# Decoder step with 32 experts: a stage for half of the next expert's down weights, and h made one tile a round

## The chip, the cores and the metric

One core of a Trainium2 chip runs the whole kernel. The metric is the device time of one execution in microseconds (us); lower is better. TensorE (PE) multiplies, VectorE (DVE), ScalarE (ACT) and GpSimd (POOL) do the elementwise work, SyncE (SP) issues nearly all weight transfers, and 16 DMA engines carry them from HBM.

## What is computed

One decoder layer on 256 prompt tokens and 64 sample tokens (8 sequences of 8), all in float32, with D = 1024:

```python
h = layer_norm(ALPHA * x + gate1 * (merged @ w_o), ln1_g, ln1_b)
v = h * (1 + scale2) + shift2
# for each of 32 experts e, on the tokens whose top 4 hold it:
up = x_e @ w_up[e] + b_up[e]                      # 1024 -> 2048
glu, lin = min(up[:, :D], 7), clip(up[:, D:], -7, 7)
f_e = (glu * sigmoid(1.702 * glu) * (lin + 1)) @ w_down[e] + b_down[e]
y = layer_norm(ALPHA * h + gate2 * sum_of_gated(f_e), ln2_g, ln2_b)
```

Ahead of it stand the conditioning vectors, a convolution and a pooling branch, which give `merged`. The experts' weights are 12 MB each, 384 MB in all, and each is read once.

## The kernel before

**Memory.** The ring has six slots of 2 MB ([128, 4096] float32). An expert fills it exactly: four up chunks (c = 0 to 3, 2 MB each, slots 0, 4, 2, 3) and four down chunks (c = 4 to 7, 1 MB each, two in slot 5 and two in slot 1). The buffer `front` holds, one after the other and beside each other, the activations of the first part, then V (columns 0 to 3071), the raw b_up rows and later norm 1's gain and offset (3072 to 5119), and in the end the four rows of the tail (gate2 for prompt and samples, ln2_g, ln2_b, 0 to 4095).

**Stages.** The first part (up to about 250 us) streams w_ada, w_in, w_out and w_o through the ring. Then the tokens are routed, and a table is made: the expert of each round, the number of rounds done before each expert, and their sum G. A round takes up to 64 of an expert's tokens; an expert with more has a second round on the same weights. V is split into three bf16 parts (`v_part_ready` counts nine pieces), from which later rounds gather their rows.

**A round on TensorE** (L882 to L938): bias; the up products of chunks 0 to 3 (L899), between them the combines of the round before (L875, onto the token rows) and `token_rows` (L863); the gather of the next round's rows (L800); the last combine; transposes of the activations (L924) and of the next rows (L809); the down products of chunks 4 to 7 (L933). When a chunk has been read, `expert_used[c]` is raised; the last up chunk and the last down chunk raise `bank_full` of their PSUM bank instead.

**SyncE** (L462 to L478) sends expert 0's chunks as soon as their slots are free. Then, for every further expert and in the order 0 to 7, it waits until the expert before has used the chunk in all its rounds, and sends it. Issues leave in this order only: a wait holds up all that follow.

**VectorE** in a round (L1374 to L1412): the low part of the last result (L1356), the one-hots of the next round (L1305), the sums into Y (L1370), the token mask and gate (L1401, L1403), and, when the up products are there, clamp and activation (L1388 to L1397) on which the transposes wait.

**GpSimd** (L536 to L565) subtracts the parts of V, loads norm 1's two rows, makes h of the three tiles with three operations each (L549, L551, L553), sends the loads of the tail rows (L556 to L561), and does nothing until the end.

Of the kernel before, what the change touches and what calls it, by code (L numbers as in the profile page):

```python
# [12 lines left out]
ALU = mybir.AluOpType  # L13
# [3 lines left out]
P = 128  # L17
D = 1024
# [10 lines left out]
E = 32  # L29
# [17 lines left out]
CH = 4096  # L47
UP_CHUNKS, DOWN_CHUNKS = 4, 4
EXPERT_CHUNKS = UP_CHUNKS + DOWN_CHUNKS
# [7 lines left out]
HIGH_SLOT = (2, 3)  # L57
ROW_SLOT = (5, 1)
EXPERT_SLOT = (0, 4, 2, 3, 5, 1)
IN_ORDER = (1, 2, 0, 3, 4, 5, 6, 7)  # L60


# [16 lines left out]
B_UP, B_X, B_DOWN, B_T, B_XT, B_C = (0, 1), 4, 2, 3, 5, (6, 7)  # L79
# [7 lines left out]
PARTS = tuple((t, q) for q in range(3) for t in TILE_ORDER)  # L87
# [13 lines left out]
def front_uses(bank):  # L101
    return len(in_bank(bank))


def program(nc, a, o):
    ctx = ExitStack()
    with ctx:
# [3 lines left out]
        def sem(name):  # L111
            return ctx.enter_context(nc.semaphore(name))
# [3 lines left out]
        ring = sb("ring", [P, RING, CH])  # L116
        front = sb("front", [P, 18720])
# [3 lines left out]
        small = sb("small", [P, 700])  # L121
        table = sb("table", [1, 192], I32)
# [62 lines left out]

        V = region(front, 0, 3, D)
        b_up_rows = region(front, 3072, 2 * D)
        norm1_rows = region(front, 3072, 2, D)
        b_up_parts = region(front, 5120, D).bitcast(BF16)
        v_T = region(front, 8292, KC, NT)  # L190

# [20 lines left out]

        onehot_T = nc.alloc_sbuf_tensor_at("onehot_T", [P, 3 * P], F32R, offset=start + 4 * (RING * CH + 6664))
        O_parts = nc.alloc_sbuf_tensor_at("O_parts", [P, 2, 512], F32R, offset=start + 4 * (RING * CH + 11368))
        w_pool = region(small, 160, 4, P)
        w_router = region(small, 160, KC, E)
        b_router = region(small, 672 - 256, E)
# [24 lines left out]
        bank_full = [sem(f"bank_full{b}") for b in range(8)]  # L242
# [2 lines left out]
        chunk_used = [sem(f"chunk_used{s}") for s in range(RING)]  # L245
        expert_landed = [sem(f"expert_landed{c}") for c in range(EXPERT_CHUNKS)]
        expert_used = [sem(f"expert_used{c}") for c in range(EXPERT_CHUNKS)]
        const_landed = sem("const_landed")
        tables_landed = sem("tables_landed")
        rows_landed = sem("rows_landed")  # L250
# [16 lines left out]
        v_part_ready = sem("v_part_ready")  # L267
# [18 lines left out]
        norm1_again = sem("norm1_again")  # L286
        h_step = sem("h_step")
        h_ready = sem("h_ready")
# [16 lines left out]
        onehot_ready = sem("onehot_ready")  # L305
# [61 lines left out]
        def _(sp):  # L367
# [86 lines left out]
            def expert_chunk(c, e):  # L454

                if c < UP_CHUNKS:
                    src = a["w_up"][0].rearrange("e (k p b) m -> p e k (b m)", k=UP_CHUNKS, p=P)[:, e, c]
                else:
                    src = a["w_down"][0].rearrange("e (m p b) n -> p e m (b n)", m=DOWN_CHUNKS, p=P)[:, e, c - UP_CHUNKS]
                sp.dma_start(expert_chunk_at(c), src).then_inc(expert_landed[c], 16)  # L460
# [7 lines left out]
                expert_chunk(c, 0)  # L468
            sp.wait_ge(table_ready, 1)
            ends_with = {UP_CHUNKS - 1: B_UP[1], EXPERT_CHUNKS - 1: B_DOWN}  # L470
            with sp.Fori(1, E) as e:
                rounds_done = sp.value_load(table[0:1, bass.ds(e + 127, 1)], min_val=1, max_val=52)
                for c in range(EXPERT_CHUNKS):
                    if c in ends_with:
                        sp.wait_ge(bank_full[ends_with[c]], rounds_done + front_uses(ends_with[c]))
                    else:
                        sp.wait_ge(expert_used[c], rounds_done)
                    expert_chunk(c, e)  # L478


        @block.gpsimd
        def _(pool):
# [46 lines left out]
            pool.memset(onehot_T[:, :].bitcast(F32), 0.0).then_inc(cleared, 1)  # L529
            pool.wait_ge(rank_rows_ready, 1)  # L530
            pool.memset(Y, 0.0).then_inc(cleared, 1)

            pool.wait_ge(bank_full[B_X], front_uses(B_X) + 1)
            pool.wait_ge(route_ready, 1)
            pool.wait_ge(O_low_ready, 2)
            for t, q in RESTS:  # L536
                r = ROWS[t]
# [1 line left out]
                pool.tensor_tensor(V[0:r, t, :], V[0:r, t, :], v_parts[0:r, PART_AT[t][q], :], ALU.subtract).then_inc(v_rest_ready, 1)  # L539

            pool.wait_ge(b_up_ready, 1)
            pool.dma_start(norm1_rows[:, 0, :], a["ln1_g"][0].partition_broadcast(P)).then_inc(norm1_again, 16)
            pool.dma_start(norm1_rows[:, 1, :], a["ln1_b"][0].partition_broadcast(P)).then_inc(norm1_again, 16)
            pool.wait_ge(norm1_again, 32)
            for i, t in enumerate(TILE_ORDER):
                r = ROWS[t]
                row = hx[0:r, t, :]
                pool.wait_ge(row_normed, i + 1)
                pool.tensor_tensor(row, row, norm1_rows[0:r, 0, :], ALU.mult).then_inc(h_step, 1)  # L549
                pool.wait_ge(h_step, 2 * i + 1)  # L550
                pool.tensor_tensor(row, row, norm1_rows[0:r, 1, :], ALU.add).then_inc(h_step, 1)  # L551
                pool.wait_ge(h_step, 2 * i + 2)
                pool.tensor_scalar(row, row, ALPHA, 1.0, ALU.mult, ALU.mult).then_inc(h_ready, 1)  # L553
            pool.wait_ge(v_part_ready, len(PARTS))
            pool.wait_ge(h_ready, 3)
            pool.dma_start(tail_rows[:, 0:D], mod_rows[0, 5 * D:].partition_broadcast(P)).then_inc(tail_landed, 16)  # L556
            for s in range(NSEQ):
                pool.dma_start(tail_rows[TSEQ * s:TSEQ * (s + 1), D:2 * D],
# [1 line left out]
            pool.dma_start(tail_rows[:, 2 * D:3 * D], a["ln2_g"][0].partition_broadcast(P)).then_inc(tail_landed, 16)  # L560
            pool.dma_start(tail_rows[:, 3 * D:], a["ln2_b"][0].partition_broadcast(P)).then_inc(tail_landed, 16)  # L561

            pool.wait_ge(table_ready, 1)
            G = pool.value_load(table[0:1, 159:160], min_val=1, max_val=52)
            pool.wait_ge(tail_landed, 16 * (3 + NSEQ))  # L565
            pool.wait_ge(onehot_ready, G + 1)
# [1 line left out]
            for i, t in enumerate((1, 2)):  # L568
                r = ROWS[t]
# [7 lines left out]
            for t in range(2):  # L577
                row = out_rows[:, t, :]
# [12 lines left out]
        def _(pe):  # L591
# [290 lines left out]
            with pe.Fori(0, G) as g:  # L882
                e = pe.value_load(table[0:1, bass.ds(g, 1)], min_val=0, max_val=E - 1)
                for j in range(2):
                    b = B_UP[j]
# [28 lines left out]
                c = UP_CHUNKS - 1  # L914
# [12 lines left out]
                pe.wait_ge(actT_ready, g + 1)  # L927
                for m in range(DOWN_CHUNKS):
                    j, hh = divmod(m, 2)
                    pe.wait_ge(expert_landed[UP_CHUNKS + m], e * 16 + 16)  # L930
                    for b in range(2):
                        for h in range(2):
                            last = mm(bank[B_DOWN][64 * h:64 * h + 64, :], act_T[:, 2 * j + b, 64 * hh:64 * hh + 64],  # L933
                                      expert_chunk_at(UP_CHUNKS + m)[:, b * 1024 + h * 512:b * 1024 + (h + 1) * 512],
                                      start=m == 0 and b == 0, stop=m == DOWN_CHUNKS - 1 and b == 1)
                    if m < DOWN_CHUNKS - 1:
# [556 lines left out]
```

## Time and profile before

| | us |
|---|---|
| time, median of 3 runs | 1293.86 (1293.81 to 1295.07) |
| the profiled execution: time | 1293.17 |
| the profiled execution: span, first to last instruction | 1291.3 |
| PE busy | 1202.0 (93%) |
| DVE busy | 564.5 (44%) |
| ACT busy | 255.9 (20%) |
| POOL busy | 161.3 (12%) |
| DMA, mean over the span | 361 GB/s |

A row of a timeline or of the chain gives the start in us from the span's start and the duration in us; "x16" counts merged instructions. In groups by line the numbers behind the bar are busy us, the mean of one in ns, and idle us before them with what released the engine. L899 is line 899 of the kernel before. A MATMUL's duration overlaps its neighbours', so TensorE's pace is read from the chain.

### The profile page before, as it was taken

To read this page: it belongs to the slowest core of one execution; us is meant where nothing else is said; L and a number is where in the kernel's file an instruction comes from. 1 tells how busy PE (TensorE), PEld (TensorE's weight loads), DVE (VectorE), ACT (ScalarE), POOL (GpSimd) and SP (SyncE) were. 2 spreads that over 40 slices of the span, in tenths; PEclk is the share of its full clock that TensorE was granted. 3 is DMA by queue.
4 is the path that set the end of the run, shared out by engine and by line. 5 is a ranking of instruction groups with operands and counts; after the bars stand their busy time and mean duration, and the time that the engine had idled before them with its cause. 6 is when DMAs were issued, how large, how long until landed. Compare 5 with 4: busy or idle time off the path is not lost.

```text
span 1291.3 us, 17054 instructions
## 1 busy us (share of the span) xinstructions
PE 1202.0 (93%) x5960; PEld 520.4 (40%) x5961; DVE 564.5 (44%) x1059; ACT 255.9 (20%) x404; POOL 161.3 (12%) x96
## 2 busy tenths in 40 slices
PE   5999999979899999989999999999999999999991
PEld 2588886523333333333333333333333333333330
DVE  0407906764443443334443443433444434434457
ACT  1523210242121211111111211211211212111121
POOL 0456452044200000000000000000000000000024
PEclk9899999879899999999999999999999999999995
DMA  9866696459999999999996999997899999699961
GB/s 350 312 248 264 247 304 236 141 222 420 400 425 427 425 427 425 426 425 426 426 411 270 427 426 426 428 426 325 356 428 427 426 427 427 265 423 427 425 257 41
DMA packets 54732, 466.33 MB, mean 361 GB/s; under 512 B 5463, under 2 KB 5623, under 8 KB 18585
## 3 DMA queue, kind: packets, MB, share of 16 engines
q1 hardware_dynamic: 52761, 460.11, 86.7%
q0 software_dynamic: 1952, 5.97, 1.4%
q8 instruction: 12, 0.20, 0.1%
q14 instruction: 7, 0.06, 0.0%
HBM read 464.29 MB, written 1.77 MB: 361 GB/s over the span
## 4 chain that ended last, share of the span: by engine, by line
PE 63%; DMA 26%; DVE 7%; ACT 1%; POOL 1%; issue 1%; SPq 1%; DVEq 0%; ACTq 0%; POOLq 0%
PE bank L899 26%; DMA ring<-in_w_up 24%; PE bank L933 12%; PE bank L685 8%; PE bank L875 3%; PE bank L736 3%; DMA ring<-in_w_in 2%; PE bank L753 2%; PE bank L800 2%; PE bank L671 2%; PE bank L924 1%; DVE front L1397 1%; PE bank L629 1%; ACT front L1090 1%; POOL front L539 1%
## 5 line engine op out<-in xcount | busy, mean ns | idle before, releaser
L899 PE MATMUL bank<-ring,front 128*64 128x512 f32 x2240 | 505.9, 597 | 22.1 <-DMA ring<-in_w_up 22.1
L899 PEld LDWEIGHTS bank<-ring,front 128*64 128x64 f32 x2240 | 153.0, 137 | 317.2 <-issue 269.5
L933 PE MATMUL bank<-ring,front 128*64 128x512 f32 x1120 | 250.0, 599 | 7.0 <-ACT front L1090 7.0
L1370 DVE TENSOR_TENSOR front<-front,bank 128x512 f32<-128x512 f32 (+1 forms) x210 | 143.9, 685 | 57.4 <-PE bank L875 35.7
L1356 DVE TENSOR_TENSOR O_parts<-bank,O_parts 64x512 fp32r<-64x512 f32 x70 | 48.2, 689 | 239.1 <-ACT O_parts L1056 234.6
L933 PEld LDWEIGHTS bank<-ring,front 128*64 128x64 f32 x1120 | 77.8, 138 | 155.3 <-issue 141.5
L1087 ACT ACTIVATE front<-front 128x256 f32<-128x256 f32 x70 | 29.2, 417 | 505.1 <-DVE front L1388 505.1
L571 POOL TENSOR_TENSOR parts_home<-front 128x1024 f32<-128x1024 f32 (+1 forms) x2 | 5.2, 2577 | 918.1 <-DVE onehot_T L1411 918.1
L1388 DVE TENSOR_SCALAR front<-bank 128x256 f32<-128x256 f32 x70 | 29.7, 424 | 165.2 <-PE bank L899 163.9
L875 PE MATMUL bank<-O_parts,onehot_T 128*128 128x512 f32 x216 | 81.1, 454 | 10.5 <-DVE front L1436 6.3
L1056 ACT ACTIVATE O_parts<-bank 64x512 fp32r<-64x512 f32 x70 | 41.4, 592 | 237.0 <-PE bank L933 236.2
L490 POOL TENSOR_TENSOR ring_parts<-ring,ring_parts 128x1024 fp32r<-128x1024 f32 x28 | 68.2, 2468 | 81.5 <-ACT ring_parts L967 81.5
L800 PE MATMUL bank<-parts_home,front 128*64 128x512 bf16 (+1 forms) x560 | 70.5, 382 | 0.0
L685 PE MATMUL bank<-u_high,ring_parts 128*128 128x320 f32 x448 | 68.7, 310 | 0.0
L685 PEld LDWEIGHTS bank<-u_high,ring_parts 128*128 128x128 f32 x448 | 66.1, 188 | 5.1 <-issue 5.1
L875 PEld LDWEIGHTS bank<-O_parts,onehot_T 128*128 128x128 f32 x216 | 32.9, 190 | 78.4 <-issue 70.2
L800 PEld LDWEIGHTS bank<-parts_home,front 128*64 128x64 bf16 (+1 forms) x560 | 32.3, 109 | 52.7 <-issue 35.3
L1305 DVE TENSOR_TENSOR front<-const,front 128x192 bf16 x35 | 15.4, 440 | 85.0 <-issue 85.0
L1397 DVE SCALAR_TENSOR_TENSOR front<-front 128x256 f32<-128x256 f32 x70 | 50.4, 720 | 3.3 <-ACT front L1087 0.8
L1087 ACT ACT_TABLE_LOAD x35 | 44.9, 1283 | 0.6
L736 PE MATMUL bank<-front,ring 128*128 128x320 f32 x128 | 34.7, 433 | 0.0
L685 PE MATMUL bank<-u_low,ring_parts 128*128 128x320 f32 x224 | 34.0, 309 | 0.0
(217 smaller groups left out, 875.9 us busy)
## 6 DMA issues: line engine op xcount, KB each, us to landing
ring<-in_w_up SPq DMA_DIRECT2D x128, 2048.0 KB, 18.7
ring<-in_w_down SPq DMA_DIRECT2D x128, 1024.0 KB, 17.8
ring<-in_w_ada SPq DMA_DIRECT2D x12, 2048.0 KB, 11.9
ring<-in_w_in SPq DMA_DIRECT2D x8, 2048.0 KB, 8.3
ring<-in_w_o SPq DMA_DIRECT2D x2, 2048.0 KB, 21.4
hx<-in_x_prompt SPq DMA_DIRECT2D x2, 1024.0 KB, 7.9
ring<-in_w_out_a SPq DMA_DIRECT2D x1, 2048.0 KB, 7.7
ring<-in_w_out_b SPq DMA_DIRECT2D x1, 2048.0 KB, 7.4
```

Source lines behind the costliest of these rows:

```text
L490: pool.tensor_tensor(ring_parts[:, slot, part], ring[:, slot, part], ring_parts[:, HIGH_SLOT[i % 2], part].bitcast(F32), ALU.subtract).the ...
L685: return mm(blocks[j][:, 0:NT], w[:, k, j * P:(j + 1) * P], u[:, k, :], start=start, stop=stop)
L736: last = mm(ps[:, 0:NT], w[:, k, m * P:(m + 1) * P], y[:, k, :], start=k == 0, stop=k == 3)
L800: last = mm(bank[B_X][64 * h:64 * h + 64, :], S[0:r, t, :], v_parts[0:r, at, h * 512:(h + 1) * 512], start=i == 0, stop=i == len(GATHER) - 1)
L875: mm(bank[b][:, :], onehot_T[:, t * P:(t + 1) * P], O_parts[:, h, :], start=True, stop=True).then_inc(bank_full[b], 1)
L899: last = mm(bank[B_UP[j]][64 * h:64 * h + 64, :], x_T[:, (c % 2) * 2 + b, 64 * (c // 2):64 * (c // 2) + 64], w[:, :, at:at + 256], start=F ...
L933: last = mm(bank[B_DOWN][64 * h:64 * h + 64, :], act_T[:, 2 * j + b, 64 * hh:64 * hh + 64], expert_chunk_at(UP_CHUNKS + m)[:, b * 1024 + h ...
L1056: AF(O_parts[rows, h, :], src[rows, :], ACT.Copy).then_inc(O_high_ready, 1)
L1087: AF(sig[:, j, :], glu[:, j, :], ACT.Sigmoid, scale=SWISH).then_inc(sig_ready, 1)
L1356: signal(TT(O_parts[other, h, :], src[rows, :], O_parts[rows, h, :].bitcast(F32), ALU.subtract), O_low_ready, 2 * n + h + 1)
L1370: signal(TT(Y[0:r, 2 * t + h, :], Y[0:r, 2 * t + h, :], bank[b][0:r, :], ALU.add), bank_free[b], value)
L1397: signal(STT(by_row, in_rows(lin), slot_gate, in_rows(sig), ALU.mult, ALU.mult), act_ready, 2 * g + j + 1)
```

## The change

The first 4096 columns of `front` (V, and the first part of the raw b_up rows) become a stage of 2 MB once V's parts and the bias parts are made. The down chunks 6 and 7 of an expert are no longer sent to slot 1 after its chunk 5, but one expert earlier into the stage. When the previous expert's last down products are done, GpSimd copies the stage to slot 1 (one instruction of 128x4096), and raises `staged_ready`; on that wait TensorE, ahead of chunk 6, and SyncE, before it refills the stage. SyncE's order becomes: chunks 0 to 3 of expert 1, the stage for 1, chunks 4 and 5 of expert 1, the stage for 2, and from there chunks 0 to 5 of e and the stage for e + 1. A 1x1 TENSOR_TENSOR stands ahead of each copy. Norm 1's offset row moves to columns 12392 on. h is made of one tile behind each of the first three copies, and not before VectorE's last operation of rounds 1, 2 and 3. The tail rows, which lie where the stage is, are loaded after the last copy and after the last expert's chunk 3 has landed; before, they were loaded right behind h.

```diff
+STAGED = UP_CHUNKS + 2
...
+        stage = region(front, 0, CH)
-        norm1_rows = region(front, 3072, 2, D)
+        norm1_gain, norm1_offset = region(front, 4096, D), region(front, 12392, D)
+        mark = region(small, 672, 4)
...
...
-            with sp.Fori(1, E) as e:
-                rounds_done = sp.value_load(table[0:1, bass.ds(e + 127, 1)], min_val=1, max_val=52)
-                for c in range(EXPERT_CHUNKS):
+            def stage_chunks(e):
+                for c in range(STAGED, EXPERT_CHUNKS):
+                    src = a["w_down"][0].rearrange("e (m p b) n -> p e m (b n)", m=DOWN_CHUNKS, p=P)[:, e, c - UP_CHUNKS]
+                    sp.dma_start(stage[:, (c - STAGED) * 2048:(c - STAGED + 1) * 2048], src).then_inc(staged_landed, 16)
+            def next_expert(e, rounds_done):
+                for c in range(STAGED):
                     if c in ends_with:
                         sp.wait_ge(bank_full[ends_with[c]], rounds_done + front_uses(ends_with[c]))
                     else:
                         sp.wait_ge(expert_used[c], rounds_done)
                     expert_chunk(c, e)
+                    if c == UP_CHUNKS - 1 and isinstance(e, int) and e == 1:
+                        sp.wait_ge(v_part_ready, len(PARTS))
+                        sp.wait_ge(b_up_ready, 1)
+                        stage_chunks(1)
+            next_expert(1, ...)
+            sp.wait_ge(staged_ready, 2)
+            stage_chunks(2)
+            with sp.Fori(2, E - 1) as e:
+                next_expert(e, ...)
+                sp.wait_ge(staged_ready, e + 1)
+                stage_chunks(e + 1)
+            next_expert(E - 1, ...)
...
+            pool.wait_ge(expert_landed[STAGED], 16)
+            pool.wait_ge(expert_landed[STAGED + 1], 16)
+            pool.memset(mark[0:1, 0:1], 0.0).then_inc(staged_ready, 1)
...
+            def move_staged(e):
+                rounds_done = pool.value_load(table[0:1, bass.ds(e + 127, 1)], min_val=1, max_val=52)
+                pool.wait_ge(staged_landed, 32 * e)
+                pool.wait_ge(bank_full[B_DOWN], rounds_done + front_uses(B_DOWN))
+                pool.tensor_tensor(mark[0:1, 1:2], mark[0:1, 0:1], mark[0:1, 0:1], ALU.add)
+                pool.tensor_copy(ring[:, EXPERT_SLOT[UP_CHUNKS + 1], :], stage).then_inc(staged_ready, 1)
+            pool.wait_ge(table_ready, 1)
             for i, t in enumerate(TILE_ORDER):
                 r = ROWS[t]
                 row = hx[0:r, t, :]
+                move_staged(i + 1)
                 pool.wait_ge(row_normed, i + 1)
-                pool.tensor_tensor(row, row, norm1_rows[0:r, 0, :], ALU.mult).then_inc(h_step, 1)
+                pool.wait_ge(onehot_ready, i + 3)
+                pool.tensor_tensor(row, row, norm1_gain[0:r, :], ALU.mult).then_inc(h_step, 1)
...
-            pool.wait_ge(v_part_ready, len(PARTS))
-            pool.wait_ge(h_ready, 3)
+            with pool.Fori(4, E) as e:
+                move_staged(e)
+            pool.wait_ge(staged_ready, E)
+            pool.wait_ge(expert_landed[UP_CHUNKS - 1], 16 * E)
             pool.dma_start(tail_rows[:, 0:D], mod_rows[0, 5 * D:].partition_broadcast(P)).then_inc(tail_landed, 16)
...
...
-                    pe.wait_ge(expert_landed[UP_CHUNKS + m], e * 16 + 16)
+                    if UP_CHUNKS + m < STAGED:
+                        pe.wait_ge(expert_landed[UP_CHUNKS + m], e * 16 + 16)
+                    else:
+                        pe.wait_ge(staged_ready, e + 1)

```

The semaphores are `staged_landed` (the stage's transfers) and `staged_ready` (1 for expert 0, then one for each copy).

## Rows read from the trace of the kernel before

**Rows 1.** The page, part 2: what the 16 DMA engines moved in 40 slices.

```profile
GB/s 350 312 248 264 247 304 236 141 222 420 400 425 427 425 427 425 426 425 426 426 411 270 427 426 426 428 426 325 356 428 427 426 427 427 265 423 427 425 257 41
```

**Rows 2.** The chain that ended last, in order of time: start us, us, what.

```profile
408.76 23.72 DMA ring<-in_w_up
...
436.35 25.63 DMA ring<-in_w_up
...
676.22 7.09 PE bank L933 x32
...
703.27 7.09 PE bank L933 x32
...
834.82 24.10 DMA ring<-in_w_up
...
923.07 7.09 PE bank L933 x32
...
1081.72 25.64 DMA ring<-in_w_up
```

**Rows 3.** Timeline of SyncE's queue: start us, us, line, transfer, number of issues.

```profile
309.19 12.55 SPq L460 DMA_DIRECT2D ring<-in_w_up  x4
...
342.43 12.54 SPq L460 DMA_DIRECT2D ring<-in_w_up  x4
...
687.36 12.54 SPq L460 DMA_DIRECT2D ring<-in_w_up  x4
```

**Rows 4.** Issue to landing of the ring transfers sent at 309.2, 342.4 and 687.4.

```profile
DMA to landing us min/median/max: 13.6/13.6/13.6
...
DMA to landing us min/median/max: 16.3/16.3/16.3
...
DMA to landing us min/median/max: 7.7/7.7/7.7
```

**Rows 5.** Ring transfers sent at 707.1, 926.9 and 1219.4, each with its landing.

```profile
L460 SPq DMA_DIRECT2D ring<-in_w_down x1: 332/332/332, 707.1 to 707.1; - x1
DMA to landing us min/median/max: 9.2/9.2/9.2
...
L460 SPq DMA_DIRECT2D ring<-in_w_down x1: 333/333/333, 926.9 to 926.9; - x1
DMA to landing us min/median/max: 8.3/8.3/8.3
...
L460 SPq DMA_DIRECT2D ring<-in_w_up x1: 333/333/333, 1219.4 to 1219.4; - x1
DMA to landing us min/median/max: 18.6/18.6/18.6
```

**Rows 6.** GpSimd by line and form: busy us, mean ns of one.

```profile
L553 POOL TENSOR_SCALAR hx<-hx 128x1024 f32<-128x1024 f32 x2 | 2.1, 1072 | 0.2
L517 POOL CAST front<-front 96x2048 bf16<-96x2048 f32 x1 | 1.9, 1887 | 11.3 <-DMA front<-in_b_up 11.3
```

**Rows 7.** Timelines of GpSimd and VectorE near 321, and L1397 on the page.

```profile
320.65 2.48 POOL L549 TENSOR_TENSOR hx<-hx,front 128x1024 f32<-128x1024 f32 x1
...
320.94 2.67 DVE L1397 SCALAR_TENSOR_TENSOR front<-front 128x256 f32<-128x256 f32 x1
...
L1397 DVE SCALAR_TENSOR_TENSOR front<-front 128x256 f32<-128x256 f32 x70 | 50.4, 720 | 3.3 <-ACT front L1087 0.8
```

**Rows 8.** Timeline of a plain round: one-hot, sum, and TensorE's second combine.

```profile
769.05 0.36 DVE L1305 TENSOR_TENSOR front<-const,front 128x192 bf16 x1 [2.40 <-issue]
...
769.55 1.50 DVE L1370 TENSOR_TENSOR front<-front,bank 128x512 f32<-128x512 f32 x2
...
772.81 0.74 PE L875 MATMUL bank<-O_parts,onehot_T 128*128 128x512 f32 x2
```

**Rows 9.** The last tail load to landing; VectorE's first use of the tail rows.

```profile
front<-in_ln_b POOLq DMA_DIRECT2D x1, 512.0 KB, 21.0
...
1251.46 5.48 DVE L1425 TENSOR_TENSOR parts_home<-front 128x512 f32<-128x512 f32 x2 [0.36 <-DVE onehot_T L1411]
```

More of the change, by code:

```diff
@@ L247, in program @@
         expert_used = [sem(f"expert_used{c}") for c in range(EXPERT_CHUNKS)]
+        staged_landed = sem("staged_landed")
+        staged_ready = sem("staged_ready")
         const_landed = sem("const_landed")
@@ L478, in _ @@
                     expert_chunk(c, e)
+                    if c == UP_CHUNKS - 1 and isinstance(e, int) and e == 1:
+                        sp.wait_ge(v_part_ready, len(PARTS))
+                        sp.wait_ge(b_up_ready, 1)
+                        stage_chunks(1)
+            next_expert(1, sp.value_load(table[0:1, 128:129], min_val=1, max_val=52))
+            sp.wait_ge(staged_ready, 2)
+            stage_chunks(2)
+            with sp.Fori(2, E - 1) as e:
+                next_expert(e, sp.value_load(table[0:1, bass.ds(e + 127, 1)], min_val=1, max_val=52))
+                sp.wait_ge(staged_ready, e + 1)
+                stage_chunks(e + 1)
+            next_expert(E - 1, sp.value_load(table[0:1, E + 126:E + 127], min_val=1, max_val=52))
         @block.gpsimd
@@ L541, in _ @@
             pool.wait_ge(b_up_ready, 1)
-            pool.dma_start(norm1_rows[:, 0, :], a["ln1_g"][0].partition_broadcast(P)).then_inc(norm1_again, 16)
-            pool.dma_start(norm1_rows[:, 1, :], a["ln1_b"][0].partition_broadcast(P)).then_inc(norm1_again, 16)
+            pool.dma_start(norm1_gain, a["ln1_g"][0].partition_broadcast(P)).then_inc(norm1_again, 16)
+            pool.dma_start(norm1_offset, a["ln1_b"][0].partition_broadcast(P)).then_inc(norm1_again, 16)
             pool.wait_ge(norm1_again, 32)
+            def move_staged(e):
[5 more added lines that the diff above has]
+            pool.wait_ge(table_ready, 1)
             for i, t in enumerate(TILE_ORDER):
@@ L547, in _ @@
                 row = hx[0:r, t, :]
+                move_staged(i + 1)
                 pool.wait_ge(row_normed, i + 1)
-                pool.tensor_tensor(row, row, norm1_rows[0:r, 0, :], ALU.mult).then_inc(h_step, 1)
+                pool.wait_ge(onehot_ready, i + 3)
+                pool.tensor_tensor(row, row, norm1_gain[0:r, :], ALU.mult).then_inc(h_step, 1)
                 pool.wait_ge(h_step, 2 * i + 1)
-                pool.tensor_tensor(row, row, norm1_rows[0:r, 1, :], ALU.add).then_inc(h_step, 1)
+                pool.tensor_tensor(row, row, norm1_offset[0:r, :], ALU.add).then_inc(h_step, 1)
                 pool.wait_ge(h_step, 2 * i + 2)
                 pool.tensor_scalar(row, row, ALPHA, 1.0, ALU.mult, ALU.mult).then_inc(h_ready, 1)
-            pool.wait_ge(v_part_ready, len(PARTS))
-            pool.wait_ge(h_ready, 3)
+            with pool.Fori(4, E) as e:
+                move_staged(e)
+            pool.wait_ge(staged_ready, E)
+            pool.wait_ge(expert_landed[UP_CHUNKS - 1], 16 * E)
             pool.dma_start(tail_rows[:, 0:D], mod_rows[0, 5 * D:].partition_broadcast(P)).then_inc(tail_landed, 16)
@@ L561, in _ @@
             pool.dma_start(tail_rows[:, 3 * D:], a["ln2_b"][0].partition_broadcast(P)).then_inc(tail_landed, 16)
-            pool.wait_ge(table_ready, 1)
             G = pool.value_load(table[0:1, 159:160], min_val=1, max_val=52)
@@ L935, in _ @@
                                       start=m == 0 and b == 0, stop=m == DOWN_CHUNKS - 1 and b == 1)
-                    if m < DOWN_CHUNKS - 1:
+                    if UP_CHUNKS + m < STAGED:
                         last.then_inc(expert_used[UP_CHUNKS + m], 1)
```

## The prediction

> **What bounds the kernel now.** I read the page's slices first, then the expert stage's chain in order of time, then SyncE's own issues and their landings. From the tenth slice on the weights come in at 400 to 428 GB/s, with falls to 270, 325, 356 and 265 and at the end [rows 1]. At 426 GB/s a 2 MB up chunk costs 4.92 us (2.097 MB), a 1 MB down chunk 2.46 us, one expert 29.5 us.
>
> The chain [rows 2] shows two kinds of round. Where it holds pieces of TensorE alone, a round takes 27.05 us (676.22 to 703.27, the down products of two rounds in a row). Where "DMA ring<-in_w_up" stands in it, a round takes 29.5 us (432.48 to 461.98, the landings of two experts' last up chunk). I number the experts 0 to 31 by SyncE's sets of issues: the set at 309.19 is expert 2's, 342.43 expert 3's, 687.36 expert 14's [rows 3]. There are 31 sets; between two lie 27 to 33 us, except three times, in the slices of the falls, when one round more passes: experts 13, 20 and 27 have two rounds. So the stage is: DMA-bound up to 13; 13 doubles, the DMA stands idle and then has a lead, which shrinks by 29.5 - 27.05 = 2.45 us a round; TensorE-bound until the DMA sets the pace again at 858.9 (expert 19) and, after expert 20's second round, at 1107.4 (expert 27) [rows 2]; after 27 TensorE-bound to the end. A microsecond on the DMA's path counts in the first, second and third stretch, and in the last only beyond its slack. What is always waited for is the **last up chunk (U3)**, not the down weights.
>
> **The order of the transfers.** I write U0 to U3 and D4 to D7 for an expert's chunks. Before: U(e) D4 D5 D6 D7(e) U(e+1). After: U(e) D4 D5(e) then S(e+1), which are D6 and D7 of the next expert, then U(e+1). Between one expert's U3 and the next one's U3 lie 12 MB in both orders, also after a two-round expert. The added 2 MB of room is filled in the idle time as before by as many bytes, and the next S must again be fetched before the next U. So the look-ahead gives nothing in the steady stage. Only the start differs: expert 0 is loaded whole, and SyncE puts S(1) behind U3(1), since V must be free. From U0(2) on the stream holds 2 MB more: **+4.92 us** for all of the first stretch, which is DMA-bound at its end. No later idle time gives it back: TensorE's arrival at expert 13's second use of U0, on which the DMA then waits, is itself late by that.
>
> **The tail rows moved.** GpSimd's loads for the end (512 KB + 8 x 32 KB + 512 KB + 512 KB = 1.83 MB) were sent at 327 to 333 and now follow U3(31). U0(2) was issued at 309.19 and landed 13.6 later, at 322.8; U0(3) at 342.43, 16.3 later, at 358.7 [rows 3, 4]. That is 35.9 us where an expert takes 29.5. The loads fell there (ln2_b landed 21.0 us after its issue [rows 9]), so they cost 6.4 us of a full stream: **-6.4 us**. By bytes alone it is 4.3, the lower bound of the credit.
>
> **The copy and its wait.** Each expert now has a GpSimd value load (before its waits, beside idle time), a 1x1 TENSOR_TENSOR and a 128x4096 f32 copy. The nearest rows are one-input operations: CAST 96x2048 in 1887 ns, 0.92 ns an element, and TENSOR_SCALAR 128x1024 in 1072 ns, 1.05 [rows 6]: 3.8 to 4.3 us; I take 4.0, nearer the cast because it too only moves. Bounds far out are 3.8 and the two-input rate (2.48 us for 1024, 2.42 ns: 9.9 us [rows 7]). The copy starts when the previous expert's down products end, with some 0.4 us for wake-up and the 1x1 operation, and SyncE wakes 0.2 us after it: S(e+1) is issued 4.6 us after that end. An issue into an idle queue lands 7.7 us later [rows 4], of which 4.92 are data, so 2.8 us are fixed. S(e+1)'s data can therefore follow D5(e) without a hole only if D5(e) lands at least 7.4 us after the end of the down products of e-1.
>
> Sentence by itself: the Trainium skill, "GPSIMD Engine Reference", section "3.1 Elementwise — side-by-side cycle accounting", gives 1.03 cycles an element at 1.2 GHz for such bodies, an estimate of 3.5 us for this copy; the rows above say 3.8 to 4.3. By the page each hole below would be 0.5 us smaller, the sum 1.5 us less.
>
> The holes: (a) **At the start** copy 1 waits for S(1), and behind S(1) only D4 and D5 of expert 1 (4.92 us) are queued: 7.4 - 4.9 = **+2.5 us**. (b) **After 13**: down products end at 703.27 + 7.09 = 710.36 [rows 2]; D5(14), issued at 707.1, landed 9.2 later, at 716.3 [rows 5]: 5.9 us, hole **+1.5**. (c) **After 20**: 923.07 + 7.09 = 930.16 against 926.9 + 8.3 = 935.2: 5.0, hole **+2.4** [rows 2, 5]. The hole after 27 is like these but falls where U3(31) lands at 1219.4 + 18.6 = 1238.0 [rows 5], while TensorE, at 27.05 a round, wants it some 5 us later: free. For all other experts D5 lands later against the down products (each round 2.45 more: 5.0 + 2.45 = 7.45 one round after the double, and the hole itself moves D5 later too), so the wait is met. SyncE's queue holds the next U0 behind it, which needed TensorE's use of U0 some 4 us into the round anyway. At zero hole each, the sum is 6.4 less; at 9.9 us of copy each is 5.9 more.
>
> **GpSimd beside VectorE.** In the trace a VectorE operation with both inputs in SBUF stood still while GpSimd ran: the L1397 product whose mean is 0.72 took 2.67 us from 320.94, ending just after GpSimd's TENSOR_TENSOR of 320.65 to 323.13 [rows 7]. The first operation that this can hit is the one-hot (L1305), at 769.05 in a plain round, 4.6 us after the down products' end (757.39 + 7.09). The copy ends at 4.4. If it is hit, there is slack: the sums behind it end at 769.55 + 1.50 = 771.05 and TensorE's second combine comes at 772.81 [rows 8], 1.76 us. So nothing, up to a copy of about 5.9 us. This cover is what decides the third rival.
>
> Sentence by itself: the Trainium skill, "SBUF — State Buffer", section "🔬 SBUF: two separate sides", says the shared port pair is locked for a whole instruction, and the other engine blocks; the trace agrees (2.67 against 0.7). It speaks against one long copy, but alters nothing while the one-hot has its slack.
>
> **h in three rounds.** The nine GpSimd operations (some 18 us at 308 to 327) made round 1 last 33 us; spread out, they fall behind each round's VectorE work. Round 1 returns to 27.05, but the DMA, full in those slices (420 and 400 GB/s, with the small loads) [rows 1], decides in the first stretch: worth 0 (and lets TensorE meet the later chunks). Its two norm loads only change their place. The tile behind which the second copy queues delays it by 2 us, when the DMA has over 8 us of queued work: 0.
>
> **The end.** The tail loads start when U3(31) has landed, about 1238.0 + 4.9 + 2 = 1245; issue takes 5.7 us; with D4 and D5(31) they are 9.2 us of bytes, 11 with the surcharge seen: landed about 1256. VectorE first needs them at 1251.46 [rows 9] + 4.9 = 1256. I take 0, and 0 to +4 for the range (alone behind a full queue ln2_b needed 21 us).
>
> **Sum**: 4.9 - 6.4 + 2.5 + 1.5 + 2.4 = **+4.9 us**. The profiled execution is 1293.17 us with a span of 1291.3; the median of the runs, 1293.86, lies 0.7 above. On the median: 1293.86 + 4.9 = **1298.8 us**.
>
> **The rivals.** (1) *The stream restarts without holes* (SyncE's issue overlaps what the DMA still has): 4.9 - 6.4 = -1.5, 1292.4 us. For it: only a few microseconds are missing. Against: SyncE issues in order, and D5 is the last thing queued. (2) *The room does help*: the three idle times of the DMA (the 270, 325 and 265 GB/s slices [rows 1]) let the stage take 4.92 us of weights each that are then not in the way of U; two are followed by DMA-bound rounds: 4.9 - 9.8 = -4.9, 1289.0 us. Against it stands the count of bytes between two U3. (3) *The copy is slow, or blocked*: at 5.9 us each of three holes is 1.9 longer, 5.7 in all, 1304.5 us; from there on each further microsecond also delays the second combine in the some 18 TensorE-bound rounds. (4) *The tail loads come late*: +4, 1302.8 us. (5) *The moved loads were worth only their bytes*: 2.1 less credit, 1300.9.
>
> **How the numbers follow.** Forecast, with (5) beside it: 0.55. Rival 1: 0.18; rival 2: 0.10; rival 3: 0.09; rival 4: 0.08. Some 0.2% (2.6 us) is what a measurement of this kernel tells from no change. Rival 1 is "same", and so is a tenth of the forecast's case, where the holes come out half as big. Faster 0.10, same 0.24, slower 0.66. The range leaves out rival 2 and the far half of rival 3: 1291.5 to 1306.
>
> **What would show it.** Right: the first DMA release in the chain at expert 3 rather than 5; landings of U0(2) 7 us later; no slice at 400 near 340 us; short falls of the DMA behind 14's and 21's D5; a copy of 4 us in 31 rounds; the rounds at 27.05 unchanged; shift after experts 13, 20 and 27 near 1.0, 2.5 and 4.9 (the first holds up to expert 13). Wrong: a TensorE wait on GpSimd, one-hots later than 5 us into the round, or DMA idle times shorter by 5 us.

## The result, and the profile after

The changed kernel takes 1297.64 us (median of 12 runs, 1295.29 to 1300.54), the kernel before on the same chip 1293.84 (12 runs, 1291.06 to 1295.11): ratio **1.0031 [1.0023, 1.0040]**, slower by 3.8 us by the medians and 4.0 by the ratio. The forecast was 1298.8 and "slower". The profiled execution takes 1300.16 us with a span of 1298.4; it is 2.5 above its own median, and the part ahead of the expert stage, where nothing was changed, is 1.5 us longer in it than in the profile before. So all positions below are counted from one event, SyncE's issue of expert 1's first up chunk: 281.3 us in the profile before, 282.8 in the profile after.

| | before | after |
|---|---|---|
| execution of the profile / span | 1293.17 / 1291.3 | 1300.16 / 1298.4 |
| PE, DVE, ACT, POOL busy | 1202.0, 564.5, 255.9, 161.3 | 1203.8, 562.2, 255.7, 276.2 |
| U3(13) landed, from that issue | 387.3 | 387.5 |
| U3(20) landed | 607.1 | 610.05 |
| U3(27) landed | 826.0 | 831.6 |
| end of the span | 1010.0 | 1015.6 |

The page after, parts 2, 5 and 6. These are the slices that answer to [rows 1], the two new operations, and the groups of the copy's transfers.

```profile
GB/s 342 300 248 264 249 301 246 138 222 385 429 428 426 427 425 427 424 426 426 426 396 302 400 426 428 427 426 305 336 428 430 424 427 426 259 396 427 427 278 41
...
L940 PE MATMUL bank<-ring,front 128*64 128x512 f32 x2240 | 506.9, 597 | 32.2 <-DMA ring<-in_w_up 32.2
...
L579 POOL TENSOR_TENSOR small<-small 1x1 f32<-1x1 f32 x31 | 5.7, 183 | 769.2 <-PE bank L977 747.8
...
L580 POOL COPY ring<-front 128x4096 f32<-128x4096 f32 x31 | 111.2, 3587 | 0.0
...
ring<-in_w_down SPq DMA_DIRECT2D x66, 1024.0 KB, 20.5
front<-in_w_down SPq DMA_DIRECT2D x62, 1024.0 KB, 18.0
```

The slice at 340 us, 400 before, is 429: the tail rows no longer lie in it. The slices of the double rounds read 396/302/400, 305/336 and 259/396, where [rows 1] have 411/270/427, 325/356 and 265/423: each slice behind a double is lower, by what the stream lost when it started again.

The chain after, in order of time (start us, us, what); it answers to [rows 2].

```profile
326.50 7.09 PE bank L977 x32
...
349.85 25.19 DMA ring<-in_w_up
...
378.92 25.65 DMA ring<-in_w_up
...
644.67 25.65 DMA ring<-in_w_up
...
677.90 7.09 PE bank L977 x32
...
704.96 7.09 PE bank L977 x32
...
867.23 25.63 DMA ring<-in_w_up
...
1088.76 25.67 DMA ring<-in_w_up
```

The first release by the DMA, 349.85 + 25.19 = 375.0 us, is U3 of expert 3; before it was expert 5's at 432.5 [rows 2]. From there on the first stretch is DMA-bound at 29.5 us a round (landings 375.0 to 670.3, ten rounds). A TensorE-bound round still takes 27.06 us (677.90 to 704.96).

### The profile page after: what moved, and what is told of

Same layout as the page of the kernel before. It is cut to its first block, busy times and chain, and to the rows that moved or that the text cites. A ratio compares the mean times of both kernels' runs of the same rounds, so it can differ in the third digit from the quotient of the medians.

```text
span 1298.4 us, 17386 instructions
## 1 busy us (share of the span) xinstructions
PE 1203.8 (93%) x5960; PEld 519.8 (40%) x5961; DVE 562.2 (43%) x1059; ACT 255.7 (20%) x404; POOL 276.2 (21%) x160
## 4 chain that ended last, share of the span: by engine, by line
PE 56%; DMA 33%; DVE 6%; ACT 1%; POOL 1%; issue 1%; SPq 0%; DVEq 0%; ACTq 0%; POOLq 0%
DMA ring<-in_w_up 31%; PE bank L940 23%; PE bank L977 10%; PE bank L726 8%; PE bank L777 3%; PE bank L916 2%; PE bank L794 2%; DMA ring<-in_w_ada 2%; PE bank L841 2%; PE bank L712 2%; PE bank L670 1%; POOL front L567 1%; PE bank L965 1%; ACT front L1134 1%; DVE front L1441 1%
## 5 line engine op out<-in xcount | busy, mean ns | idle before, releaser
L579 POOL TENSOR_TENSOR small<-small 1x1 f32<-1x1 f32 x31 | 5.7, 183 | 769.2 <-PE bank L977 747.8
L580 POOL COPY ring<-front 128x4096 f32<-128x4096 f32 x31 | 111.2, 3587 | 0.0
L1441 DVE SCALAR_TENSOR_TENSOR front<-front 128x256 f32<-128x256 f32 x70 | 47.8, 683 | 3.0 <-ACT front L1131 0.6
## 6 DMA issues: line engine op xcount, KB each, us to landing
ring<-in_w_up SPq DMA_DIRECT2D x128, 2048.0 KB, 21.9
```

Of the source, the lines that this page charges most:

```text
L580: pool.tensor_copy(ring[:, EXPERT_SLOT[UP_CHUNKS + 1], :], stage).then_inc(staged_ready, 1)
L1441: signal(STT(by_row, in_rows(lin), slot_gate, in_rows(sig), ALU.mult, ALU.mult), act_ready, 2 * g + j + 1)
```

## Where the stream stops

Timeline of GpSimd in the changed kernel at the end of expert 13 (start us, us, engine, line, operation, in brackets what it waited for):

```profile
712.14 0.18 POOL L579 TENSOR_TENSOR small<-small 1x1 f32<-1x1 f32 x1 [52.86 <-PE bank L977]
712.27 3.59 POOL L580 COPY ring<-front 128x4096 f32<-128x4096 f32 x1
```

SyncE's timeline there (D4 and D5 of expert 14, the two halves of the refill, U0 to U3):

```profile
707.07 2.05 SPq L465 DMA_DIRECT2D ring<-in_w_down  x2
716.04 0.85 SPq L481 DMA_DIRECT2D front<-in_w_down  x2
717.99 10.66 SPq L465 DMA_DIRECT2D ring<-in_w_up  x4
```

The DMA engines from 712 to 724 us, in 40 slices of 0.3 us:

```profile
GB/s 437 437 437 437 437 437 437 437 437 437 355 246 164 82 27 27 246 0 218 27 328 410 437 410 382 410 410 410 410 437 410 437 410 410 437 546 464 246 628 246
```

The refill's two transfers, from issue to landing:

```profile
DMA to landing us min/median/max: 6.9/8.0/9.2
```

The down products end at 704.96 + 7.09 = 712.05. The copy runs from 712.27 to 715.86, and the stage's refill is issued at 716.04, 4.0 us after that end. By then the DMA engines had begun to run dry, one after another from 715.0 on; D5(14) landed at 717.5. They are full again at 718.3, 2.3 us after the issue. The two halves of the refill landed 6.9 and 9.2 us after their issues at 716.04 and 716.55 (the last fence), the second at 725.7, where 4.92 us of bytes behind D5 would have been 722.4: a **hole of 3.3 us**. Worked out in the same way the hole at the start is 1.4 us (D5(1) 319.59, second half of S(2) 325.95), after 20 it is 2.3 (940.0, 947.2) and after 27 2.3 (1161.8, 1169.0).

Counted in bytes the first three holes are more alike. The DMA moved 210 GB/s from 316 to 321 us, 259 from 714 to 719.5 and 265 from 937 to 942.5; against a full 427 that is 2.5, 2.2 and 2.1 us of missing data. TensorE waits for landings, so the account goes by these.

## The experiments

Each line: ratio to the kernel before, with 95% interval; medians. "Chunk" and the names U, D, S are the prediction's.

| | ratio | us, and before |
|---|---|---|
| the change | 1.0031 [1.0023, 1.0040] | 1297.64, 1293.84 |
| e1: only the tail loads moved late | 0.9969 [0.9957, 0.9981] | 1289.20, 1292.53 |
| e2: only h spread | 1.0009 [0.9998, 1.0020] | 1293.48, 1292.53 |
| e4: the copy made twice | 1.0140 [1.0125, 1.0156] | 1310.50, 1292.53 |
| e5: copy and refill in halves | 1.0004 [0.9994, 1.0015] | 1292.98, 1292.53 |
| e6: only 64 columns copied | 0.9991 [0.9977, 1.0004] | 1291.56, 1293.21 |
| e3: refill behind U3 | 1.0052 [1.0035, 1.0069] | 1299.10, 1293.21 |
| e8: as e3, refill early after a double | 0.9997 [0.9983, 1.0011] | 1292.72, 1293.21 |
| e9: tail loads in the DMA's idle time | **0.9951 [0.9931, 0.9970]** | 1286.66, 1293.58 |
| e10: as e8, copy behind VectorE's work | 0.9970 [0.9960, 0.9980] | 1289.63, 1293.58 |

### e1, the term of the tail rows alone

```diff
+            pool.wait_ge(expert_landed[UP_CHUNKS - 1], 16 * E)
             pool.dma_start(tail_rows[:, 0:D], ...)
```

The kernel before with this one wait.

> The kernel before, with the loads of the tail rows held until the last expert's chunk 3 has landed, and nothing else of the change. Main theory: these loads cost the full weight stream 6.4 us near 330 us, and everything behind expert 13 moves forward by that: ratio 0.995 (1287.4 us); U0(3) lands 29.5 us after U0(2), not 35.9; the first wait of the chain on the DMA comes at expert 8 instead of 5. Rival 'only their bytes': -4.3 us, 0.9967. Rival 'they come late at the end': the DMA gain stays, but VectorE's first use of the tail rows waits for them, 0.998.

U3(13), U3(20) and U3(27) landed 6.1, 6.1 and 5.5 us earlier than before, counted from the common issue. That is the moved term (predicted 6.4, by bytes 4.3). At the end part of it went back; the timeline of VectorE in e1:

```profile
1249.59 3.46 DVE L1426 TENSOR_TENSOR parts_home<-front 128x512 f32<-128x512 f32 x2 [2.58 <-DMA front<-in_ln_b]
...
1258.83 2.67 DVE L1440 TENSOR_TENSOR parts_home<-parts_home,front 128x512 f32<-128x512 f32 x1
```

VectorE was ready at 1247.0 and waited 2.6 us for the last row. Later an operation of 0.69 us took 2.67 beside GpSimd. Counted from the common issue the end is 3.3 us earlier, not 6, so the ratio lies between the main theory (0.995) and the rival with late rows (0.998). It would also fit the rival of bytes alone (0.9967); the landings, 6.1 us earlier and not 4.3, rule that out.

### e2, h spread

```diff
                 pool.wait_ge(row_normed, i + 1)
+                pool.wait_ge(onehot_ready, i + 3)
```

> The kernel before, with h made of one tile behind VectorE's last operation of rounds 1, 2 and 3 (the tail loads still follow h, so they are sent near 390 us, still into a full stream). Main theory: round 1 shrinks from 33.2 to 27.05 us, but the DMA decides from expert 5 on, so the time stays: 1.000 within 0.001. Rival 'round 1's 6 us of VectorE standing still are on the path': 0.995.

No difference. The chain shows one round that the later tail loads stretched. U3(13) landed 0.6 us later than before, so near 390 us these loads cost about what they cost near 330:

```profile
402.95 29.93 DMA ring<-in_w_up
...
436.75 25.66 DMA ring<-in_w_up
```

### e6, the copy shortened to nothing

```diff
-                pool.tensor_copy(ring[:, EXPERT_SLOT[UP_CHUNKS + 1], :], stage)...
+                pool.tensor_copy(ring[:, EXPERT_SLOT[UP_CHUNKS + 1], 0:64], stage[:, 0:64])...
```

The changed kernel with all its waits and transfers; 4032 of the 4096 columns are not copied.

> The changed kernel, with GpSimd's copy cut to 128x64 (it leaves out the rest of the copy; all transfers, waits and other work stay). Main theory: the refill is let go 3.5 us earlier and all three holes close: -7.2 us against the changed kernel, 0.9975 against before (1290.7 us): the order's +4.9 and the moved loads' -6.4 are left, and VectorE's operations are as before. Rival 'the restart costs, not the copy': 1.003. Rival 'VectorE was held up by the copies': below 0.995.

SyncE in e6 issues the refill well before the queue is empty (D5(14) lands at 713.7, the halves at 716.2 and 718.7). Its timeline:

```profile
703.27 2.05 SPq L465 DMA_DIRECT2D ring<-in_w_down  x2
708.87 0.85 SPq L481 DMA_DIRECT2D front<-in_w_down  x2
```

The DMA engines in e6 from 700 to 740 us, in slices of 1 us:

```profile
GB/s 410 426 459 426 393 426 418 393 418 426 442 410 377 426 418 442 451 475 459 377 459 410 426 426 442 426 442 426 426 459 410 442 426 393 426 459 369 410 410 442
```

There is no hole. From the common issue the landings of U3(13), U3(20) and U3(27) are 386.0, 605.3 and 824.6, the end 1008.6: 1.3, 1.8, 1.45 and 1.5 us **earlier** than before. This is +4.92 for the order and -6.4 (or -6.1, by e1) for the tail rows: the two terms hold together. Against the changed kernel it is 1.5 us at U3(13), 4.75 at U3(20) and 7.0 at U3(27), so the three holes are **1.5, 3.2 and 2.3 us, 7.0 in all**, as the landings read above say. The expectation of 0.9975 took the holes off the median of the runs, and missed by 2 us; its terms, added up from the positions, fit. By the runs the copy costs 0.40% (1.0031 against 0.9991), 5.2 us, less than the 7.0 of the one profile; the two intervals leave room for some 3 to 7 us.

### e4, the copy twice

```diff
+                pool.tensor_copy(ring[:, EXPERT_SLOT[UP_CHUNKS + 1], :], stage).then_inc(copied_once, 1)
+                pool.wait_ge(copied_once, e)
+                pool.tensor_tensor(mark[0:1, 2:3], mark[0:1, 0:1], mark[0:1, 0:1], ALU.add)
                 pool.tensor_copy(ring[:, EXPERT_SLOT[UP_CHUNKS + 1], :], stage).then_inc(staged_ready, 1)
```

> The changed kernel, with GpSimd's copy done twice (3.6 us more before the refill is let go). Main theory: each of the three holes that count (start, after 13, after 20) grows by 3.6 to 4.0 us, 11 to 12 in all; the copies now end 7.7 us after the down products, so the one-hot, due at 4.6, is blocked for 3 us, of which 1.8 are slack: 1.3 us more for each TensorE-bound round, of which only those behind expert 27 count (5 rounds, some 6 us). 17 us above the changed kernel: 1.0165 against before (1315 us). Without the lock's effect: 1.0125. Rival 'the copy's length is not what the stream waits for': 1.003.

Against the changed kernel U3(13) is 4.3 us later, U3(20) 5.8, U3(27) 8.6, the end 12.4. Some 17 were expected, so the terms were set too high. Two mechanisms, which the prediction had kept apart, are seen at once. The refill comes 3.8 us later (first hole +4.3; after 13 only +1.5, since a queue that had been empty for longer gave the first megabyte back in 4.8 us, not 6.9; after 20 +2.8, a sum of 8.6 where 11 to 12 were expected). And the one-hot of VectorE now falls beside the second copy, here in one round of e4 (GpSimd, then VectorE):

```profile
717.47 3.59 POOL L584 COPY ring<-front 128x4096 f32<-128x4096 f32 x1
...
718.04 3.23 DVE L1353 TENSOR_TENSOR front<-const,front 128x192 bf16 x1 [2.42 <-issue]
721.41 1.50 DVE L1418 TENSOR_TENSOR front<-front,bank 128x512 f32<-128x512 f32 x2
722.15 0.19 PEld L920 LDWEIGHTS bank<-O_parts,onehot_T 128*128 128x128 f32 x1 [1.18 <-DVE front L1418]
```

The one-hot takes 3.23 us, not 0.36, and TensorE waits 1.18 us for the sum. TensorE-bound rounds take 28.0 us (the blocked one-hots of the last stretch, in the chain, start at 1166.46, 1194.44 and 1222.45) and not 27.06: 0.94 each, after the 1.76 us of slack that [rows 8] showed; the four behind expert 27 make the last 3.8 us. The DMA engines in e4 from 717 to 729 us, in 40 slices of 0.3 us; the refill is issued at 721.23, into engines that have been empty for over 2 us:

```profile
GB/s 191 82 55 27 27 0 0 0 0 0 0 0 0 0 0 0 0 218 109 164 109 355 437 437 437 437 437 410 437 410 437 437 437 437 437 492 683 218 601 273
```

The full rate is back at 723.3 to 723.6, 2.1 to 2.4 us after the issue. In the changed kernel it took 2.3 us (716.04 to 718.3). The data restart in about the same time in both; the landing of the first megabyte is what comes later in the changed kernel.

With the one copy of the change the one-hot is untouched:

```profile
766.38 3.59 POOL L580 COPY ring<-front 128x4096 f32<-128x4096 f32 x1
...
770.73 0.36 DVE L1349 TENSOR_TENSOR front<-const,front 128x192 bf16 x1 [2.40 <-issue]
```

### e5, the refill released by half the copy

```diff
-                pool.tensor_copy(ring[:, EXPERT_SLOT[UP_CHUNKS + 1], :], stage).then_inc(staged_ready, 1)
+                pool.tensor_copy(ring[:, EXPERT_SLOT[UP_CHUNKS + 1], 0:2048], stage[:, 0:2048]).then_inc(half_ready, 1)
+                pool.tensor_copy(ring[:, EXPERT_SLOT[UP_CHUNKS + 1], 2048:], stage[:, 2048:]).then_inc(staged_ready, 1)
...
+                    sp.wait_ge(half_ready if c == STAGED else staged_ready, e - 1 if c == STAGED else e)
```

> The changed kernel, with the copy in two halves of 128x2048 and SyncE refilling each half as soon as it is copied: the first refill is let go 1.8 us earlier. Main theory: the holes shrink by 1.5 (start), 1.8 (after 13) and 1.8 (after 20), 5.1 us: ratio 0.999 against before (1292.8 us). Rival 'the hole is the restart of an idle queue, not the wait for the copy': no change against the changed kernel, 1.003.

Issued 2.3 us after the down products' end and not 4.0, the refill is almost in time: after 13 the hole is 1.0 us (713.9 to 719.85 for 4.92 us of bytes), at the start 0.2. U3(13), U3(20) and U3(27) come 1.1, 3.5 and 5.1 us earlier than in the changed kernel, and 5.1 was expected. So it is the time of the refill's issue, not the copy as such, that the change pays for; with halves it costs what the tail rows give.

### e3 and e8, does the room ever help?

In e3 the stage of expert e is filled behind U3(e), so that nothing is put ahead of an up chunk that was not there in the kernel before; the copy is made in halves, each on its own transfer's landing. e8 puts it ahead of U0 again for experts 14, 21 and 28, where the DMA has idle time to fill.

```diff
+            early = ()                  # e8: (14, 21, 28)
+            for e in range(1, E):
+                if e in early:
+                    sp.wait_ge(staged_ready, e)
+                    stage_chunks(e)
+                next_expert(e, ...)     # in it, behind U3:
+                    if c == UP_CHUNKS - 1 and e not in early:
+                        ...
+                            sp.wait_ge(staged_ready, e)
+                        stage_chunks(e)
```

> The changed kernel, with the stage for expert e sent behind its own chunk 3 for every e (as the change does for expert 1 alone) and copied in two halves when each has landed, and SyncE's loop written out. The refill then waits for a copy that was done a round before: no holes, and the stream up to each chunk 3 holds the 12 MB of before, without the 2 MB more at the start. Main theory: -6.4 us against before (only the moved tail loads are left): 0.995, 1287.4 us, with up to 1 us lost where a copy half blocks VectorE's activation. Rival 'the stage sent early is worth something by itself': slower than the changed kernel, over 1.003. Rival 'the copies beside the activation cost more than the slack of 2.4 us a round': 0.997 to 1.005, with the 29.5 us rounds longer.

> The kernel with the stage behind chunk 3, except that for experts 14, 21 and 28 the stage is sent ahead of chunk 0, into the idle time that the second round of 13, 20 and 27 leaves (those numbers are fitted to these inputs' table). Here the 2 MB that the idle time takes are really gone from the stream in front of the next chunks 3. Main theory: the DMA-bound stretch behind 13 loses 3.1 us (expert 19's 0.6 and 20's 2.45) and that behind 20 its 2.3 us: -11.8 us against before, 0.991, 1282 us; no wait of TensorE on the DMA after expert 13. Rival 'the added room gives nothing anywhere': as the kernel with the stage behind chunk 3, 0.995.

e3: U3(13) is 5.8 us earlier than before, which is the tail rows' term (6.1 by e1) without the +4.92 of the order. But U3(27) is only 0.5 earlier, and the end 7.1 later. The copy now waits for its data, and that lands while the activation is made. Timelines of GpSimd and VectorE in e3:

```profile
576.10 1.88 POOL L581 COPY ring<-front 128x2048 f32<-128x2048 f32 x1
...
576.28 1.99 DVE L1439 SCALAR_TENSOR_TENSOR front<-front 128x256 f32<-128x256 f32 x1
...
578.84 1.88 POOL L584 COPY ring<-front 128x2048 f32<-128x2048 f32 x1
...
579.92 1.08 DVE L1439 SCALAR_TENSOR_TENSOR front<-front 128x256 f32<-128x256 f32 x1
```

L1439 takes 0.42 us undisturbed. TensorE waits for the activation at the transposes. The cost shows where SyncE issues U0(14), which follows TensorE's last use of U0: 22.0 us after the landing of U3(13), against 18.7 in e1; behind U3(20) it is 20.8 against 18.7, behind U3(27) 21.9 against 18.7.

e8 removes the DMA from the chain between experts 13 and 27: U3(27) comes 5.6 us earlier than before and 5.1 earlier than in e3, where 5.4 was expected of the room. From the issue of U0(14) to U3(20) e8 takes 197.5 us and e3 200.5, from U0(21) to U3(27) 199.1 and 200.8. So **the room of 2 MB can help, if the order puts it to use**: 5.1 us against e3. It did not help on balance. Against e1, which has the moved loads and no stage at all, U3(27) of e8 is only 0.15 us earlier, because the blocked activations cost as much as the room gave. Both kernels missed what was expected of them, 0.995 and 0.991.

At e3's end the last copy and then the tail loads queue behind S(31), and VectorE waits 4.7 us for them; with the blocked activation of the last stretch this makes nearly all of the 7.6 us lost between U3(27) and the end:

```profile
1257.71 3.45 DVE L1473 TENSOR_TENSOR parts_home<-front 128x512 f32<-128x512 f32 x2 [4.71 <-DMA front<-in_ln_b]
```

### e9, the tail loads in the idle time of expert 13

```diff
+            pool.wait_ge(expert_landed[EXPERT_CHUNKS - 1], 16 * 14)
             pool.dma_start(tail_rows[:, 0:D], ...)
```

The kernel before, with its loads released when D7(13) has landed.

> The kernel before, with the loads of the tail rows sent when expert 13's last chunk has landed, into the idle time of the DMA in 13's second round (11.6 us; the place is fitted to these inputs). Main theory: the 6.4 us leave the first stretch, nothing enters elsewhere, and the rows are there long before the end, so neither VectorE waits for them nor does GpSimd's last product move: -6 us, 0.9953 (1287 us), 2 us faster than with the loads held to the end. Rival 'the gain comes from somewhere else': as before or as the kernel with the loads at the end, 0.997 to 1.0.

This beats both kernels: 0.9951, 6.9 us by the medians, 4.3 by the profile (end at 1005.7 from the common issue), where 6 were expected. In this profile U3(13) is 4.6 us earlier than before, not 6.1 as in e1: from 331 to 339 us the DMA moved only 348 GB/s, some 1.5 us of missing bytes. Whether that belongs to the kernel or to this one execution is open. GpSimd issues while the DMA has nothing else to do, and the end is that of before:

```profile
670.68 0.59 POOL L557 DMA_DIRECT2D front<-mod_rows  x1 [347.79 <-DMA ring<-in_w_down]
671.27 4.04 POOL L559 DMA_DIRECT2D front<-mod_rows  x8
675.30 0.55 POOL L561 DMA_DIRECT2D front<-in_ln_g  x1
675.84 0.54 POOL L562 DMA_DIRECT2D front<-in_ln_b  x1
```

The slice of expert 13's idle time moved 364 GB/s instead of 270, and nothing is lost at the end (4.3 us earlier at U3(27) too). It is fitted to this routing: which expert has two rounds follows from the tokens.

### e10, copies out of VectorE's way

e8's order, with the copy behind VectorE's last operation of the round, TensorE waiting for each half, and the gate rows loaded in the idle time of 13 as in e9.

```diff
+                pool.wait_ge(half_landed[1], 16 * e)
                 pool.wait_ge(bank_full[B_DOWN], rounds_done + front_uses(B_DOWN))
+                pool.wait_ge(onehot_ready, rounds_done + 2)
...
-                        pe.wait_ge(staged_ready, e + 1)
+                        pe.wait_ge(half_ready if UP_CHUNKS + m == STAGED else staged_ready, e + 1)
```

> The kernel with the stage ahead of chunk 0 for experts 14, 21 and 28 and behind chunk 3 for the others, with two changes. The copies, in halves, wait for VectorE's last operation of the expert's own first round, so they run while VectorE stands still, and TensorE waits for each half by itself. The gate rows of the tail lie where norm 1's rows were and come in 13's idle time; only ln2's rows are loaded at the end. Main theory: no VectorE operation is blocked by a copy, the rounds are 27.05 us again, no wait of TensorE on the DMA from expert 14 on, and the end is not held up: -6.4 - 3.1 - 2.3 = -11.8 us, 0.991 (1282 us). Rival 'a copy half comes too late for TensorE' (it has 0.4 us to spare): 27.5 to 28 us rounds, 0.995 to 1.0. Rival 'the staged room gives nothing even so': 0.995.

It beats the kernel before by 0.3%, not by the 0.9% expected. U3(20) and U3(27) are 6.3 and 5.6 us earlier than before, in e1 6.1 and 5.5: the room gave next to nothing. From U0(14)'s issue to U3(20) it takes 200.3 us, where e8 takes 197.5. The activations are free again, but a new wait took their place. In SyncE's queue the refill and its wait for the copy stand ahead of D4 and D5, so these too leave only when the copy is done. e10's chain, then SyncE's timeline:

```profile
495.32 1.89 POOL ring L588
...
497.60 21.65 DMA front<-in_w_down
...
646.11 25.64 DMA ring<-in_w_down
...
671.80 5.37 PE bank L989 x24
```

```profile
497.23 0.81 SPq L484 DMA_DIRECT2D front<-in_w_down  x2
498.08 0.90 SPq L468 DMA_DIRECT2D ring<-in_w_down  x2
```

The loop of copy, SyncE and landing now holds the pace, and at 671.75 TensorE's wait for a **down** chunk ends, which no piece of the chain before shows; the wait itself is short (0.4 us), the loop behind it is what the chain follows. The expectation had put the stage's landing on the path, but not the two transfers behind the waiting instruction.

## Why the prediction was right, and where its terms were not

**Sign and size.** +4.9 us forecast; +3.8 by the medians of the runs, +5.6 by positions in the profiles. The executions of the changed kernel spread over 5 us, so the two do not contradict each other. The shifts at U3(13), U3(20) and U3(27) are 0.2, 2.9 and 5.6 us, where 1.0, 2.5 and 4.9 were named.

**What bounds the kernel** held: U3's landing in the DMA-bound stretches, 27.06 us a round in the others, and 12 MB between two U3 in either order.

**Order and tail rows** (+4.92 - 6.4 = -1.5): e6 measures them together as -1.3 to -1.8, e1 the second alone as -6.1. U0(2) landed 6.6 us later from the common issue (7.4 from the terms, +4.92 and a hole of 2.5, of which 1.5 came). Rival 5, that the loads are worth their bytes only (4.3), is refuted by e1.

**The copy** was set at 4.0 us and took 3.59; the prediction leaned on a cast and a scalar operation of other shapes. The figure of the Trainium skill ("GPSIMD Engine Reference", "3.1 Elementwise — side-by-side cycle accounting": an estimate of 3.5 us) was the nearer one. Rival 3, a slow or blocked copy, is out; e4 is what it would have been.

**The holes** sum to 7.0 us where 6.4 were predicted, but not where they were put: 1.4 for 2.5 at the start, 3.3 for 1.5 after 13, 2.3 for 2.4 after 20. The hole after 27 is free, as predicted: against e6 the end is 7.0 us later, and U3(27) already was. The step that was mis-sized is the fixed 2.8 us from an issue to the first data, taken from one transfer into an idle queue [rows 4] and set against the landing of D5. Less its own 2.46 us, the first megabyte of a refill took 2.4 us at the start, 4.4 after 13, 3.7 after 20, and 2.3 after 13 in e4, whose queue had been empty for longer. The copy's end was forecast late as well: the refill left 4.0 us after the down products, not 4.6. A copy too long and a restart too short nearly cancelled, so the closeness of the sum is in part luck. Rival 1, a restart without a hole, is refuted by the DMA's slices and by e6, which is what it describes.

**GpSimd beside VectorE** at nothing: right, and so was its cover. The one-hot keeps its 0.36 us; e4 uses up the 1.76 us of slack and pays 0.94 a round. The rule of the Trainium skill ("SBUF — State Buffer", "🔬 SBUF: two separate sides") is that whichever of the two starts first holds the shared ports for its whole instruction. The trace of e4 agrees: the one-hot that started 0.57 us after the copy ended 0.21 us after the copy's end.

**h** at nothing: right, by e2 (1.0009 [0.9998, 1.0020]).

**The end** at nothing: right as a sum of two parts that the prediction had not seen. Timeline of VectorE in the changed kernel:

```profile
1258.57 3.46 DVE L1469 TENSOR_TENSOR parts_home<-front 128x512 f32<-128x512 f32 x2 [0.36 <-DMA front<-in_ln_b]
1262.07 3.26 DVE L1470 TENSOR_TENSOR parts_home<-parts_home,hx 128x1024 f32<-128x1024 f32 x1
...
1267.83 2.68 DVE L1483 TENSOR_TENSOR parts_home<-parts_home,front 128x512 f32<-128x512 f32 x1
```

The rows arrive just as VectorE is ready. Its first pair takes 3.46 us instead of 5.48 [rows 9], while GpSimd starts at the same time and not 0.2 us before; in exchange the same block hits L1483, which takes 2.0 us more than its 0.69. The two cancel, which is luck. Rival 4 (+4) did not come true here, but did in e1 (a wait of 2.6) and e3 (4.7), where VectorE was ready that long before the last row.

**Rival 2**, that the room helps, is false for this order, as the count of bytes said: U3(20) and U3(27) come later, not 4.9 us earlier. e8 shows what it needs. Its price of 9.8 us was too high too: e8 was given 5.4, the excess of the DMA-bound rounds behind 13 and 20, and 5.1 came.

**What stays open** is why the first megabyte lands 2.3 us after its bytes' worth in one place and 4.4 in another. The restart of the data is not it: the full rate is back 2.0 to 2.4 us after the issue at all three holes and in e4. No run shows what makes the landings trail. Nor was a version with e9's loads and a well-ordered stage tried.

## What to carry to other kernels

Count the bytes between two landings of the chunk that is really waited for: a staging buffer that kept this count and put one more wait ahead of a refill lost here. Where the DMA is idle for some time and full for the rest, move the small loads into the idle time: by the runs one wait gave 0.5%, the best version of the stage 0.3% (their intervals touch, and by positions in the profiles e10 ends 0.6 us ahead of e9), and the wait needs no copies and no second buffer. A wait placed in an issuing engine's queue delays all that stands behind it; look at the next transfers in the queue before you ask what it costs.

## What was not expected of the hardware

Some 1.8 MB of small-row loads in a full weight stream cost 6.1 us (e1), 1.4 times their bytes at 426 GB/s. A refill issued when the last transfer's data are nearly through landed its first megabyte up to 4.4 us later than its bytes take, against 2.3 us into engines that had been empty, though the data themselves started alike (2.0 to 2.4 us after the issue). How early the refill must be issued before D5 lands, by the runs: 2.9 us ahead left a hole of 1.0 us and 3.5 us ahead one of 0.4 (e5, after 13 and after 20); at the start 2.7 us left 0.2 (e5). An issue 4.4 us or more ahead left none (e6).
